# Fused encoder layer on 8 cores: token tiles copied from PSUM by two engines, their squared sums shared by two, the variance moved into the second FFN1 chunk, SSM kernels begun one chunk later

**Profile.** How to read it: one execution, slowest core, us unless ns; L and a number is a source line. 1 busy time by engine, 2 the same in 40 slices (tenths; PEclk the granted TensorE clock), 3 DMA queues, 4 the chain that set the end, 5 groups by cost and what they waited for, 6 DMA issues and landing times.

```text
span 669.6 us, 13211 instructions; the slowest of 8 cores (662.8 to 669.6 us)
## 1 busy us (share of the span) xinstructions
PE 617.9 (92%) x5781; PEld 541.3 (81%) x5781; DVE 389.6 (58%) x595; ACT 177.8 (27%) x253; POOL 120.1 (18%) x255
## 2 busy tenths in 40 slices
PE   3799997999999999999999999999997887999965
PEld 3698997999999999999999999999965654344512
DVE  3753526875778556876669865454297994122201
ACT  3534312233221323132231314321232145110000
POOL 3686991300020002000000000022023300000000
PEclk9999998999999999999999999999998987999999
DMA  8616422423334625344232331957799999999992
GB/s 225 159 1 153 120 64 64 119 83 107 87 103 143 183 75 136 100 124 129 65 87 79 88 88 49 277 176 230 207 305 329 331 328 329 328 330 335 334 333 86
DMA packets 106713, 115.30 MB, mean 172 GB/s; under 512 B 15232, under 2 KB 87168, under 8 KB 105888
## 3 DMA queue, kind: packets, MB, share of 16 engines
q1 hardware_dynamic: 92560, 100.15, 49.0%
q0 software_dynamic: 3040, 12.06, 5.6%
q10 hardware_dynamic: 11056, 2.25, 2.1%
HBM read 107.60 MB, written 6.85 MB: 171 GB/s over the span
## 4 chain that ended last, share of the span: by engine, by line
PE 66%; issue 13%; DVE 7%; POOL 6%; DMA 4%; ACT 2%; ACTq 1%; POOLq 0%; DVEq 0%; SPq 0%
PE PS L811 52%; PE PS L831 5%; DMA mask<-in_ssm_mask 3%; POOL prm L577 2%; PE PS L1062 1%; PE PS L1031 1%; POOL prm L586 1%; DMA x_nat<-in_tokens 1%; PE PS L886 1%; PE PS L821 1%; DVE kern L1847 1%; PE PS L901 1%; DVE xl L1571 1%; PE PS L1077 1%; POOL prm L588 1%
## 5 line engine op out<-in xcount | busy, mean ns | idle before, releaser
L811 PE MATMUL PS<-xh,wh 128*128 128x264 f32 x800 | 165.1, 287 | 4.6 <-DVE xl L1571 2.0
L811 PE MATMUL PS<-xh,ring_lo 128*128 128x264 f32 x800 | 163.9, 286 | 1.0 <-issue 1.0
L811 PE MATMUL PS<-xl,wh 128*128 128x264 f32 x800 | 163.6, 286 | 0.0
L811 PEld LDWEIGHTS PS<-xh,wh 128*128 128x128 f32 x800 | 125.0, 189 | 7.7 <-issue 4.1
L811 PEld LDWEIGHTS PS<-xh,ring_lo 128*128 128x128 f32 x800 | 124.7, 190 | 0.0
L811 PEld LDWEIGHTS PS<-xl,wh 128*128 128x128 f32 x800 | 124.5, 189 | 0.0
L1557 DVE TENSOR_TENSOR ring_lo<-ring,wh 128x2048 fp32r<-128x2048 f32 (+1 forms) x41 | 83.5, 2037 | 32.8 <-ACT wh L1287 32.6
L1287 ACT ACTIVATE wh<-ring 128x2048 fp32r<-128x2048 f32 (+1 forms) x41 | 69.6, 1697 | 58.1 <-PE PS L811 45.8
L811 PE MATMUL PS<-gh,wh 128*128 128x264 f32 x352 | 71.9, 286 | 1.3 <-issue 1.3
L811 PE MATMUL PS<-gl,wh 128*128 128x264 f32 x352 | 71.8, 286 | 0.0
L811 PE MATMUL PS<-gh,ring_lo 128*128 128x264 f32 x352 | 71.3, 284 | 0.0
(11 more groups left out here) (306 smaller groups left out, 809.6 us busy)
## 6 DMA issues: line engine op xcount, KB each, us to landing
ring<-in_ffn_w_gate SPq DMA_DIRECT2D x22, 512.0 KB, 12.1
ring<-in_ffn_w_up SPq DMA_DIRECT2D x22, 512.0 KB
ring<-in_w_in SPq DMA_DIRECT2D x8, 1024.0 KB
ring<-in_ffn_w_down SPq DMA_DIRECT2D x16, 384.0 KB
ring<-in_ffn_w_down SPq DMA_DIRECT2D x16, 320.0 KB
added<-in_w_in SPq DMA_DIRECT2D x4, 1024.0 KB
more<-in_ffn_w_gate SPq DMA_DIRECT2D x4, 1024.0 KB
ring<-in_ffn_w_down SPq DMA_DIRECT2D x4, 1024.0 KB
```

The source lines that it names most:

```text
L811: ins = pe.matmul(PS[:, bank + a, 0:HALF], w[:, cols], xt[:, k, a * HALF:(a + 1) * HALF], start=k == 0 and n == 0, stop=k == nk - 1 and n ...
```

**Timings so far.**

| what | us |
|---|---|
| three timed runs | 674.97, 682.69, 716.12 (median 682.69) |
| the profiled execution, its own time | 671.36 |
| its slowest core (core 2), first to last instruction | 669.6 |
| the other cores | 662.8 to 667.8 |
| PE busy on core 2 | 617.9 (92%) |
| DVE, ACT, POOL busy on core 2 | 389.6, 177.8, 120.1 |

**Task.**

```python
h = h + 0.5 * swiglu(rmsnorm(h, ffn1_norm), ffn1_w_gate, ffn1_w_up, ffn1_w_down)   # 1024 -> 2816 -> 1024
h = h + mixer(rmsnorm(h, mix_norm), ...)      # S5 state-space branch and windowed attention, one output projection
h = h + 0.5 * swiglu(rmsnorm(h, ffn2_norm), ffn2_w_gate, ffn2_w_up, ffn2_w_down)
return rmsnorm(h, final_norm)[:, N_META:]

def rmsnorm(x, g):
    return x * rsqrt(mean(x * x, axis=-1) + EPS) * g
```

**Modification.**

`x_copied` becomes two semaphores. DVE copies the even token tiles, ACT the odd ones. POOL adds the squares of tiles 0 to 3 only, DVE those of tiles 4 to 7, after `split_lo(1)`. ACT makes the squares of tiles 4 to 7 after `split_hi(1)`, which now comes ahead of the loop over f. `sum_squares(0)` moves from the up half of chunk 0 into the gate half of chunk 1 (step 6, PSUM bank 7), and `spread_rstd(0)` from step 14 to step 20 of that half. PE's wait for the variance ahead of chunk 1 is gone. SSM_AT goes from 6 to 7.

```diff
@@ -123,7 +123,7 @@
-SSM_AT, SSM_STAGES = 6, 7
+SSM_AT, SSM_STAGES = 7, 7
@@ -647,7 +650,7 @@
                                        b_par[0, dr].rearrange("g p c -> p g c")[:, MADE[i] * GB:(MADE[i] + 1) * GB, :]
                                        ).then_inc(ssm_in, 16)
-            for k in range(KD):
+            for k in range(KD // 2):
                 pool.wait_ge(norms[0]["sq_ready"], k + 1)
                 pool.wait_ge(norms[0]["sum_ready"], k + 1)
                 pool.tensor_tensor(ssum, ssum, t1[:, k % 2], ALU.add).then_inc(norms[0]["sum_ready"], 1)
@@ -921,12 +924,13 @@
                 if f == FH + 1:
                     pe.wait_ge(down_added, KD)
                 if f == 1:
-                    pe.wait_ge(norms[0]["var_ready"], 1)
                     pe.wait_ge(act_small_done, 1)
                 ssm_evacuated(c - 1)
                 def beside_gate(step):
-                    if f == 1 and step == 14:
+                    if f == 1 and step == 6:
+                        sum_squares(0)
+                    if f == 1 and step == 20:
                         spread_rstd(0)
                 stand(4 * b, c, 0, KD, xh, xl, norms[0]["xl_ready"] if f == 0 else None, beside=beside_gate
@@ -948,8 +952,6 @@
                 def beside(step):
                     if step in (2, 14):
                         ssm_lags(c, step // 14)
-                    if f == 0 and step == 14:
-                        sum_squares(0)
                 after(pe, up_scaled, f - 1)
                 if f == 1:
@@ -982,16 +984,16 @@
             for k in range(KD):
                 if k % (KD // 2) == 0:
                     pe.wait_ge(x_loaded[2 * k // KD], 32)
-                    after(pe, x_copied, k)
+                    after(pe, x_even, k // 4)
                     for kk in range(k, k + KD // 2):
                         pe.transpose(PS[:, 0, kk * REST:(kk + 1) * REST],
                                      x_nat[0:REST, FULL, kk * P:(kk + 1) * P], ident[0:REST, 0:REST])
                 if k == KD - 1:
-                    pe.wait_ge(x_copied, 2)
+                    pe.wait_ge(x_odd, 1)
                 for t in range(FULL):
                     ins = pe.transpose(PS[:, x_bank(k), tile(t)], x_nat[:, t, k * P:(k + 1) * P], ident[:])
                 ins.then_inc(x_tr, 1)
-            pe.wait_ge(x_copied, KD // 2 + 1)
+            pe.wait_ge(x_even, 3)
             for half in (0, 1):
                 for f in range(half * FH, (half + 1) * FH):
@@ -1352,7 +1354,7 @@
             def up_step(f):
                 c, b = c_up(f), f % 2
-                if f != 1:
+                if f > 1:
                     split_hi(c + 1)
                 if f == 0:
                     act.wait_ge(lam_tr, 1)
@@ -1387,16 +1389,26 @@
             act.activation(first_copy[:], expo[:], ACT.Copy)
             act.wait_ge(gain_loaded, 16)
             for k in range(KD):
-                norm_hi(0, k, x_copied, k + 1)
-                if k >= 2:
-                    norm_square(0, k - 2)
+                if k == KD - 1:
+                    act.wait_ge(w_loaded[SLOT[0]], LOAD)
+                    act.activation(hi(0)[:, KD * P:CW], raw(0)[:, KD * P:CW], ACT.Copy).then_inc(w_hi, 1)
+                if k % 2:
+                    act.wait_ge(x_tr, k + 1)
+                    act.wait_ge(x_even, k // 4 * 2 + 1)
+                    act.activation(hT[:, k, 0:FULL * P], PS[:, x_bank(k), :], ACT.Copy).then_inc(x_odd, 1)
+                    norm_hi(0, k, x_odd, k // 2 + 1)
+                else:
+                    norm_hi(0, k, x_even, k // 2 + 1)
                 if k == 3:
                     act.wait_ge(half_loaded, 16)
                     act.activation(hi(0)[:, 0:KD * P], raw(0)[:, 0:KD * P], ACT.Copy).then_inc(w_hi, 1)
-                if k == 6:
-                    act.wait_ge(w_loaded[SLOT[0]], LOAD)
-                    act.activation(hi(0)[:, KD * P:CW], raw(0)[:, KD * P:CW], ACT.Copy).then_inc(w_hi, 1)
-            for k in (KD - 2, KD - 1):
+                    norm_square(0, 0)
+                    norm_square(0, 1)
+                if k == 5:
+                    norm_square(0, 2)
+            norm_square(0, 3)
+            split_hi(1)
+            for k in range(KD // 2, KD):
                 norm_square(0, k)
             for half in (0, 1):
                 for f in range(half * FH, (half + 1) * FH):
@@ -1696,11 +1708,14 @@
             def up_step(f):
                 c, b = c_up(f), f % 2
-                if f == 0:
-                    token_var(0)
                 if f != 1:
                     split_lo(c + 1)
                 if f == 0:
+                    for k in range(KD // 2, KD):
+                        ve.wait_ge(norms[0]["sq_ready"], k + 1)
+                        ve.wait_ge(norms[0]["sum_ready"], k + 1)
+                        ve.tensor_tensor(ssum, ssum, t1[:, k % 2], ALU.add).then_inc(norms[0]["sum_ready"], 1)
+                    token_var(0)
                     token_diag(0)
                     split_lo(c + 2)
                     ve.wait_ge(norms[0]["rstd_ready"], 1)
@@ -1736,23 +1751,21 @@
             norm_start(0)
             ve.memset(var[:], 1.0)
             for k in range(KD):
-                ve.wait_ge(x_tr, k + 1)
-                if k % (KD // 2) == 0:
-                    kk = slice(k, k + KD // 2)
-                    ve.tensor_copy(hT[:, kk, FULL * P:T],
-                                   PS[:, 0, k * REST:(k + KD // 2) * REST].rearrange("p (k n) -> p k n", n=REST))
-                ve.tensor_copy(hT[:, k, 0:FULL * P], PS[:, x_bank(k), :]).then_inc(x_copied, 1)
+                if k % 2 == 0:
+                    ve.wait_ge(x_tr, k + 1)
+                    if k % (KD // 2) == 0:
+                        kk = slice(k, k + KD // 2)
+                        ve.tensor_copy(hT[:, kk, FULL * P:T],
+                                       PS[:, 0, k * REST:(k + KD // 2) * REST].rearrange("p (k n) -> p k n", n=REST))
+                    ve.tensor_copy(hT[:, k, 0:FULL * P], PS[:, x_bank(k), :]).then_inc(x_even, 1)
                 if k == 0:
                     ve.wait_ge(gain_loaded, 16)
-                if k == 3:
-                    norm_step(0, 0)
-                if k > 2:
-                    norm_step(0, k - 2)
+                if k:
+                    norm_step(0, k - 1)
                 if k == 4:
                     ve.wait_ge(w_hi, 1)
                     ve.tensor_tensor(left(0)[:, 0:KD * P], raw(0)[:, 0:KD * P], as_f32(hi(0)[:, 0:KD * P]), ALU.subtract
                                      ).then_inc(w_lo, 1)
-            norm_step(0, KD - 2)
             norm_step(0, KD - 1)
             ve.wait_ge(w_hi, 2)
             ve.tensor_tensor(left(0)[:, KD * P:CW], raw(0)[:, KD * P:CW], as_f32(hi(0)[:, KD * P:CW]), ALU.subtract
```

10 lines of the change are left out of this document (6 added, 4 removed).

**After the run.**

| | before | changed |
|---|---|---|
| median, lowest of 21 timed runs, us | 676.07, 673.16 | 672.79, 667.49 |
| the profiled execution, its own time | 671.36 | 673.87 |
| its slowest core | 669.6 (core 2) | 672.1 (core 3) |
| the other cores | 662.8 to 667.8 | 661.8 to 670.1 |

The account below looks back on a forecast made before the run. Bound: PE, nearly always busy ahead of a DMA tail its progress releases. Late-mask core 2: start 0 to +0.7, clock +1.7, setup -6.1, down chunks +1.2, taken as -3; from 674.97, rounded to 671 us, range 659 to 682.

Parts of the forecast that it names:

- one late mask: Main case: mask DMA lands near 59 us on core 2, delaying chunk 3; -3 us in all, chance 0.5.
- Bound: DMA tail from about 485 us: loads are let go by PE's progress, so PE's earlier gain passes whole.
- Copies on two engines: up half 0 at 26.7: Start: four copies off DVE, half the sums off POOL; up half 0 begins at 26.7 us, 3.5 earlier.
- the copies bring nothing: Rival at the start: chunk 1 ends only 1 to 2 us earlier; 666 us without a late mask; chance 0.1.
- The 27.2: Start of up half 0 in us if DVE's second half split stands behind POOL's whole fourth sum.
- The variance, moved: Chunk 1: power takes 1.22 us, PE does not wait for diagonals; chunk 1 ends 20.0 us after up half 0 begins, not 20.7.
- The late constants: Small DMAs from ACT after the start: parameters copied about 1 us later; a late mask puts chunk 3 at 65.1 us.
- The wait that was to mark the slowest core: Sign: PE waits for the low half of chunk 3, with the mask as ACT's releaser.
- SSM one later: Setup in chunk 6: powers already there, so stage 0 wait and clock loss go; -6.1 us core 2, -4.4 others.
- Down chunks: Block 3: DVE work moves into the down chunks, with short PE waits in chunks 31 and 32; +1.2 us (0 to 3).
- Late-mask core: Sum on core 2: start 0 to +0.7, clock +1.7, setup -6.1, down chunks +1.2; between -3.2 and -2.5 us.
- Undisturbed core: Sum on a core without a late mask: -4.2 by chunk 1, -4.4 at setup, +1.2 in down chunks; -7.4 us.

Follow-up runs that it names:

- the start alone: The changed kernel with SSM_AT = 6, so only copies on two engines and the moved variance; ratio 0.9985 (0.9954 to 1.0015) to the kernel before.

**Why the prediction was right, and where not.**

The forecast was 3 us less than before and 671 us; measured were some 4 us less and 672.79. That they lie so close is in part luck: the 3 us stood for one late mask, while the slowest core of the profiled execution lost its gain in another way, and cores without a late mask gained less than the 7.4 forecast.

**Bound.** Right: what PE gains ahead of the tail passes, as the two products left out show by the mean span of the cores (7.3 to 8.0 us for 7.8); by the ratio alone a loss of 2 us would be possible too.

**Copies on two engines: up half 0 at 26.7.** The time is right on core 2 (26.7), and so is ACT's row of work: by the count the last `xh` is over at 23.6, and it ends at 23.25. What the gain was put down to is only half right. The step gave 3.5 us to copies taken off DVE and to sums taken off POOL beside it; the start fell by 3.1, and 2.95 of it are there with all copies on DVE. What does it is that the squares of tiles 4 to 7 come behind the split of chunk 1, and POOL's sums of them with it: `xl` and the split on DVE are then faster. Who adds those squares does not matter, and the shared copies win 1.7 us only where the squares are not moved. The count of ACT had three squares ahead of the last `xh`, but the same count with the copies left on DVE was never priced. The rival "the copies bring nothing" was right in what its name says and wrong in the 1 to 2 us that it attached to it. The 2.36 us of the second half split stood at the bad end of the range given for it.

The Trainium skill (SBUF — State Buffer, "Who interferes with whom") says that a DVE operation with two inputs in SBUF and a POOL operation that reads SBUF exclude each other. The trace agrees in two places. The fourth sum starts 0.1 us ahead of the split and ends at 25.24; 1.21 us of split behind it give 26.45, and the split ends at 26.33. And POOL's 0.46 us operation takes 2.39 beside a split of 2.33. The 27.2 that the prediction worked out by that page stood for a split behind the whole of the sum; when the split was due, 1.3 us of the sum were left.

**The variance, moved.** Right: 1.2 us for the power, no wait of PE for the diagonals. The gain behind it was sized too high: DVE starts on the end of chunk 1 20.5 us after up half 0 begins (cores 1 and 2), against 20.8 before (30.24 to 51.08), so 0.3 us are won there and not 0.7.

**The late constants.** Half right. Core 2 went as predicted: a mask late by 24.1 us, landed at 58.07 (59 predicted), chunk 3 at 64.17 (65.1 predicted), and nearly all the gain given back. The failing step is that the load of chunk 4, now issued near 33 us "among these DMAs", "makes late masks more likely than before". Its effect is another one: it holds ACT's queue at the issue, up to 8.1 us, and on core 3, the slowest, 5.3 us of PE's time and its clock went that way, a wait for `rstd_b` in chunk 1 that no rival had. The wait that was to mark the slowest core, ahead of chunk 3, is there on core 2 and only 1.0 us long on core 3. That late masks became more likely is not shown: two of the five traces with that load near 33 us have them, and two of the nine with it later. They came on a pair of neighbours (cores 2 and 3 before, changed and with the squares in their old place; 6 and 7 with the start alone).

**SSM one later.** Right in what goes: no wait at stage 0, no fall of the clock behind it. Wrong in its margin, where no mask is late. "A mask at 51 gives powers at 96.5" took the 45.5 us from a core on which ACT waited for the mask and DVE idled through the last nine of them. On core 0 the powers follow the last Sin activation by 49 us instead of 44. Laid side by side, POOL's two timelines of core 0 are 1.9 us apart at that activation, as POOL had more earlier operations to finish, and 2.1 us apart nine us before the end; the last nine add 2.8, most of it in the operation of 0.46 us that took 2.39 beside DVE's split. The powers came at 102.4: the 3.7 us of slack were a wait of 0.96, hidden behind the slack of the chunk. On core 2, where the mask was late, they followed its landing by 45.0 us, against 45.3 before, as forecast.

**Down chunks.** +1.2 predicted, +1.1 measured: 0.7 at the splits and 0.4 at the transposes of stage 4.

**Sum.** Late-mask core: -3.2 to -2.5 predicted, -2.4 by FFN1. Undisturbed core: -7.4 predicted; -4.5 to -7.2 measured, -6.3 on core 0, mostly for a start of -3.1 and not -3.5 and for 0.3 us instead of 0.7 in chunk 1. The slowest core of the profile was not that of the forecast.

**Open.** Why a mask takes 21 to 25 us on one pair of cores and 11 to 18 on the others, in some executions. With the gains in pieces of 32 bytes it was 13 to 16 on all cores, no less than otherwise, so the pieces do not set the usual landing; what sets it, and the late one, is not shown. The kernel with the wait taken later spares PE that wait by its order, but no trace with a late mask caught it doing so.

**What to carry to other kernels.**

When a change moves several things at once, price it with each of them left out, on paper first: here the part named first (copies shared) was worth 0.14 us beside the other and 1.7 without it, the moved squares 1.4 and 2.95. A start that gets earlier also moves every DMA that its progress lets go, and here a large load that slipped in among another engine's small ones held that engine at its issue; holding one load by 4 us was worth 0.4% on top of the 0.6% of the whole change (0.9899 against 0.9941). A duration taken from a chain that ran beside an idle engine does not hold once that engine has work. And where one execution stands against another, the mean span of all cores over the timed runs told apart what the slowest core's time did not.
